# Two token groups of 32 with quarter-width tiles in an eight-core encoder layer with product-key experts

**Profiler page.** The page is one execution under the profiler, slowest core; times in us unless marked ns, Lnnn a source line. Parts: engine busy times, 40 slices in busy tenths (PEclk is TensorE's granted clock), DMA queues, the critical chain, the costliest instruction groups (busy, mean ns, idle before and its releaser), DMA issues.

```text
span 304.2 us, 3231 instructions; the slowest of 8 cores (299.5 to 304.2 us)
## 1 busy us (share of the span) xinstructions
PE 207.6 (68%) x1179; PEld 117.7 (39%) x1179; DVE 171.0 (56%) x461; ACT 52.5 (17%) x146; POOL 85.3 (28%) x90
## 2 busy tenths in 40 slices
PE   8599999999889651845652474566074665666972
PEld 8598448586736321312221232222031222222651
DVE  0882000740458489855469885557987464454563
ACT  1242000670034122100011210002211000000021
POOL 2000300400017220653231175332148223325200
PEclk9689999999999996795555588555579555555697
DMA  7999999994859999999999999999999999999961
GB/s 146 315 344 319 331 348 325 324 344 168 212 205 285 303 319 343 333 336 325 327 345 326 340 331 326 312 346 331 336 336 329 340 335 331 335 345 324 334 266 34
DMA packets 12147, 93.20 MB, mean 306 GB/s; under 512 B 1378, under 2 KB 1506, under 8 KB 2660
## 3 DMA queue, kind: packets, MB, share of 16 engines
q0 software_dynamic: 9520, 67.11, 65.7%
q1 hardware_dynamic: 2388, 25.61, 26.3%
q10 hardware_dynamic: 224, 0.28, 0.3%
HBM read 92.73 MB, written 0.26 MB: 306 GB/s over the span
## 4 chain that ended last, share of the span: by engine, by line
DMA 54%; PE 30%; DVE 8%; issue 5%; ACT 1%; POOL 1%; ACTq 0%
DMA w_place<-in_experts,expert 51%; PE psum L419 6%; PE psum L412 6%; PE psum L632 5%; PE psum L549 2%; DMA q_place<-in_x_rolled 2%; PE psum L402 2%; PE psum L461 2%; PE psum L593 1%; DVE diag L1034 1%; PE psum L425 1%; PE psum L568 1%; POOL w_place L1126 1%; DVE o_place L1024 1%; PE psum L652 1%
## 5 line engine op out<-in xcount | busy, mean ns | idle before, releaser
L632 PE MATMUL psum<-w_place,diag 128*64 128x256 f32 x512 | 103.5, 551 | 82.3 <-DVE diag L1034 82.3
L1126 POOL DMA_INDIRECT w_place<-in_experts,expert x67 | 77.0, 1150 | 147.6 <-PE psum L632 110.8
L1024 DVE SCALAR_TENSOR_TENSOR o_place<-w_place,x 128x1024 f32<-128x1024 f32 x64 | 78.3, 1223 | 49.1 <-DMA w_place<-in_experts,expert 48.9
L632 PEld LDWEIGHTS psum<-w_place,diag 128*64 128x64 f32 x512 | 42.7, 188 | 140.1 <-DVE diag L1034 120.6
L764 ACT ACTIVATE active<-hidden 128x1 f32<-128x1 f32 x64 | 13.0, 203 | 153.3 <-DVE o_place L1024 153.3
L1034 DVE TENSOR_SCALAR diag<-ident,active,gate 128x64 f32<-128x64 f32 x64 | 28.3, 442 | 17.4 <-ACT active L764 17.4
L412 PE MATMUL psum<-w_place,x_place 128*128 128x256 f32 (+1 forms) x80 | 19.8, 402 | 0.0
L419 PE MATMUL psum<-x_place,w_place 128*128 128x128 f32 (+1 forms) x80 | 19.7, 403 | 0.0
L412 PEld LDWEIGHTS psum<-w_place,x_place 128*128 128x128 f32 x80 | 15.0, 192 | 3.7 <-issue 0.2
L593 PE MATMUL psum<-q_place,o_place 128*64 128x256 f32 x128 | 14.3, 380 | 0.5 <-ACT o_place L680 0.5
L419 PEld LDWEIGHTS psum<-x_place,w_place 128*128 128x128 f32 x80 | 11.4, 191 | 7.3 <-issue 7.3
(11 more groups left out here) (157 smaller groups left out, 170.2 us busy)
## 6 DMA issues: line engine op xcount, KB each, us to landing
q_place<-in_wq SPq DMA_DIRECT2D x4, 2048.0 KB, 51.2
o_place<-in_w_out SPq DMA_DIRECT2D x1, 4096.0 KB, 47.9
w_place<-in_w_in SPq DMA_DIRECT2D x1, 3072.0 KB, 23.9
w_place<-in_w_in SPq DMA_DIRECT2D x2, 1536.0 KB, 34.1
q_place<-in_x_rolled SPq DMA_DIRECT2D x4, 512.0 KB, 10.0
w_place<-in_w_in SPq DMA_DIRECT2D x2, 1024.0 KB, 13.4
q_place<-in_late SPq DMA_DIRECT2D x1, 1317.5 KB, 28.0
w_place<-in_experts,expert POOLq DMA_INDIRECT x67, 20.4
```

Source lines behind the costliest of these rows:

```text
L632: last = nc.tensor.matmul(y_halves[CHUNK * half:CHUNK * (half + 1), i, :], diag[:, s % DIAGS, :], ring[:, s % RING, at:at + 256], start=Fa ...
L1024: nc.vector.scalar_tensor_tensor(out=products[:, s % 2, :], in0=ring[:, s % RING, 0:D], scalar=1.0, in1=x1[:, :], op0=ALU.mult, op1=ALU.mu ...
L1126: return nc.gpsimd.indirect_dma_start(out=out, out_offset=None, in_=experts, element_offset=first, in_offset=bass.IndirectOffsetOnAxis(ap= ...
```

**Old kernel.**

- time, median (range): 306.35 us (306.06 to 307.2)
- profiled execution: span of the slowest core: 304.2 us (the eight cores: 299.5 to 304.2)
- busy PE, DVE, ACT, POOL: 207.6, 171.0, 52.5, 85.3 us
- chain that ended last: DMA, PE, DVE: 54%, 30%, 8%
- HBM read, mean rate: 92.73 MB, 306 GB/s over the span
- queue q0 (gathers): 67.11 MB
- queue q1 (weights, x): 25.61 MB
- median time of a gather, issue to landing: 20.4 us

**Computes.**

```python
def hybrid_mixer(x, w_in, w_out, ...):
    h = x @ w_in
    a, bq, bk, bv, cq, ck, cv, du, dv = jnp.split(h, IN_SPLITS, axis=-1)
    ...   # pooling, chunked attention, sliding window, spatial gating
    return jnp.concatenate([y_a, y_b, y_c, y_d], axis=-1) @ w_out

def peer_ffn(x, w_q, sub_keys, expert_u, expert_v):
    q = (xt @ w_q).reshape(n_tok, PEER_HEADS, 2, D_SUBKEY)      # 8 heads, 2 x 128
    sc = jnp.einsum('thzd,hznd->thzn', q, sub_keys)             # 128 keys each
    top_v, top_i = lax.top_k(sc, PEER_TOPK)                     # 16
    ...   # 16 x 16 sums, the best 16 give e_idx and, by softmax, gate
    hidden = jnp.einsum('pd,pkd->pk', xb, expert_u[idx])
    act = jax.nn.gelu(hidden, approximate=False)
    return jnp.einsum('pk,pkd->pd', g * act, expert_v[idx])

def reference(...):
    x = layer_norm(x, ln_in_g, ln_in_b)
    x = layer_norm(ALPHA * x + hybrid_mixer(x, ...), ln1_g, ln1_b)
    return layer_norm(ALPHA * x + peer_ffn(x, ...), ln2_g, ln2_b)
```

**Patch.** The 64 own tokens are treated as two groups of 32. A group's rows lie on 128 partitions as four quarters of the columns (256 each) or four heads. One gather takes four heads of 32 tokens, so steps 0 to 31 belong to group 0 and 32 to 63 to group 1. Output projection, norm, transposes and queries are made once for each group; group 0 gets its last norm and its store in the middle of the steps. Row statistics are collected over the four quarters by one matmul with a spread copy. x(0) and the first weight group are loaded in two parts, the smaller constants move between loads, wq(3) and the keys are asked for at other points, V(tb) follows right behind the transposes of its block, and the last block's transposes stand inside K(0). Six warm matmuls after the first transposes and ten in the norm are gone; eight stand before the first transposes. Cut to its core:

```diff
+TOKENS = 32
+QUARTERS = P // TOKENS
+WIDE = D // QUARTERS
+HALF_WIDE = WIDE // 2
...
-                 (("out",), "dve"), (("x1T", 0), "act"), (("x1T", 1), "dve")])
-    jobs.extend([((what, hp), "dve" if what == "sc" else "act") for what, hp in ROUTING if what != "y"])
+                 (("out", 0), "dve"), (("x1T", 0, 0), "act"), (("x1T", 0, 1), "dve"),
+                 (("q", 0), "act"), (("qT", 0), "act"), (("sc", 0), "dve"),
+                 *[(("x1", 0, r), "act") for r in range(QUARTERS)], (("x1T", 1, 0), "act"), (("x1T", 1, 1), "act"),
+                 (("q", 2), "act"), *[(("x1", 1, r), "act") for r in range(QUARTERS)], (("ln2",), "act"),
+                 (("q", 1), "act"), (("q", 3), "act"), (("qT", 1), "act"), (("sc", 1), "dve"),
+                 (("qT", 2), "act"), (("sc", 2), "dve"), (("qT", 3), "act"), (("sc", 3), "dve"),
+                 (("y", 0), None), (("y", 1), None)])
...
-WARM_MATMULS, WARM_COLUMNS = 16, 128
-WARM_IN_X = 6
-WARM_IN_NORM = 10
+WARM_MATMULS, WARM_COLUMNS = 13, 128
+WARM_IN_STATS = 8
...
-        x1_split = in_o_place(D // 2)
-        ln2_sb = in_o_place(D).rearrange("p (i n) -> p i n", i=2)
-        x1T = in_o_place(DC * CHUNK).rearrange("p (c t) -> p c t", c=DC)
+        x1_late = in_o_place(D)
+        x1_quarters = [sb("x1_quarters", [P, WIDE])[:, :], in_o_place(WIDE)]
+        ln2_sb = in_o_place(2 * WIDE).rearrange("p (i n) -> p i n", i=2)
+        x1T = [of.rearrange("p (j r t) -> p j r t", j=2, r=QUARTERS)
+               for of in (sb("x1T", [P, DC * TOKENS])[:, :], in_o_place(DC * TOKENS))]
...
-        y_ps = psum[:, BANKS, :]
-        y_halves = psum[:, BANKS:BANKS + 2, 256:512]
-        stats_ps = psum[:, BANKS + 1, 0:6]
-        pieces_ps = psum[:, BANKS + 1, 0:24]
-
+        y_bank = JOB_AT[("y", 0)] % BANKS
+        assert JOB_AT[("y", 1)] % BANKS == y_bank + 1
+        y_of = (psum[:, BANKS:BANKS + 2, 256:256 + HALF_WIDE], psum[:, y_bank:y_bank + 2, 0:HALF_WIDE])
+        late_out_ps = psum[:, BANKS, 0:WIDE]
+        pieces_ps = psum[:, BANKS + 1, 0:12 * QUARTERS]
+        warm_ps = psum[:, BANKS, 0:P]
...
-            load_x(0)
+            def load_vb(half, done):
+                n = X_CHUNKS * GROUP
+                block_in = w_in[half * n * P:(half + 1) * n * P].rearrange("(p n) -> p n", p=P)
+                load(w_place[:, half * n:(half + 1) * n], block_in, done)
+
+            load(x_in[:, 0, 0:512], x_rolled[0:P, 0:512], x_left_loaded)
+            load(x_in[:, 0, 512:D], x_rolled[0:P, 512:D], x_loaded[0])
+            load(early[:, :], early_in, early_loaded)
+            load_vb(0, vb_left_loaded)
             load_x(1)
...
+            load(ln1_sb[:, :, :], ln1_in, ln1_loaded)
             load_wq(0)
+
+            produced(sp, ("S", 1))
+            load(keys_sb[0], keys[0], keys_loaded[0])
             load_wq(1)
 
             produced(sp, ("xT", TB - 1, 1))
             load_wq(2)
 
-            produced(sp, ("out",))
-            load(keys_sb, keys, keys_loaded)
+            evacuated(sp, ("sgu",))
+            evacuated(sp, ("pool",))
+            load_wq(3)
+
+            sp.wait_ge(late_out_done, 1)
+            load(keys_sb[1], keys[1], keys_loaded[1])
             load(spread_ln2, rows_ln2_in, rows_ln2_loaded)
 
-            sp.wait_ge(x1_ready, 1)
-            load_wq(3)
             sp.wait_ge(out_ready, 1)
-            sp.dma_start(out[:, 0:512], x1_split[0:CHUNK, :]).then_inc(stored, 16)
-            sp.wait_ge(stored, 32)
+            for half in range(2):
+                store(sp, 0, half)
+            sp.wait_ge(out_ready, 2)
+            store(sp, 1, 0)
+            sp.wait_ge(stored, 64)
 
         @block.tensor
         def _(pe):
-            opened = [0]
+            closed = [0]
...
             warm(WARM_MATMULS)
+            pe.wait_ge(x_loaded[0], 16)
+            warm(WARM_IN_STATS)
             pe.wait_ge(ident_set, 1)
-            transposed_x(0)
-            warm(WARM_IN_X)
-            transposed_x(1)
-            by_token(("V", 0), "VB", 0, GROUP)
-            transposed_x(2)
-            by_token(("V", 1), "VB", 1, GROUP)
-            transposed_x(3)
-            by_token(("V", 2), "VB", 2, GROUP)
+            for tb in range(TB - 1):
+                transposed_x(tb)
+                by_token(("V", tb), "VB", tb, GROUP)
+
+            def first_keys_b():
+                ps = open_job(("K", 0))
+                pe.wait_ge(w_loaded["KB"], 16)
+                by_column(ps[:, 0:FIRST_TOKENS], "KB", 0, slice(0, FIRST_TOKENS))
+                transposed_x(TB - 1)
+                for c in range(DC):
+                    x_chunk_ready(TB - 1, c)
+                    last = nc.tensor.matmul(ps[:, FIRST_TOKENS:T], w_view("KB")[:, c, 0:P], xT[:, c, FIRST_TOKENS:T],
+                                            start=(c == 0), stop=(c == DC - 1))
+                close(("K", 0), last)
 
             def keys_b(j):
...
+            def rows(r):
+                return slice(TOKENS * r, TOKENS * (r + 1))
+
+            def out_chunk(ps, th, c, first=False, end=False):
+                for r in range(QUARTERS):
+                    last = nc.tensor.matmul(ps[rows(r), 0:WIDE], mixT[:, c, rows(th)],
+                                            w_out_sb[:, c, r * WIDE:(r + 1) * WIDE], start=first, stop=end)
+                return last
+
+            def out_alpha(ps, th, end=False):
+                at = T - CHUNK + TOKENS * th
+                for j in range(2):
+                    for r in range(QUARTERS):
+                        last = nc.tensor.matmul(ps[rows(r), j * P:(j + 1) * P], xT[:, 2 * r + j, at:at + TOKENS],
+                                                alpha_ident, start=False, stop=end and j == 1)
+                return last
+
+            ps = open_job(("out", 0))
+            for mixer, chunks in ((("pool",), (0, 1)), (("PVC",), (4, 5)), (("sgu",), (6, 7))):
                 evacuated(pe, mixer)
                 for c in chunks:
-                    for half in range(2):
-                        nc.tensor.matmul(ps[CHUNK * half:CHUNK * (half + 1), :], mixT[:, c, :],
-                                         w_out_sb[:, c, half * 512:(half + 1) * 512], start=(c == 0), stop=False)
-            for j in range(4):
-                for half in range(2):
-                    last = nc.tensor.matmul(ps[CHUNK * half:CHUNK * (half + 1), j * P:(j + 1) * P],
-                                            xT[:, 4 * half + j, OWN], alpha_ident, start=False, stop=(j == 3))
-            close(last)
-
-            def swap_stats(n, norm):
+                    out_chunk(ps, 0, c, c == 0)
...
+            def swap_stats(n, pieces):
 
                 pe.wait_ge(stats_ready, n + 1)
-                for half in range(2):
-                    to, of = (slice(CHUNK * h, CHUNK * (h + 1)) for h in (half, 1 - half))
-                    last = nc.tensor.matmul(stats_ps[to, :], ident[of, of], stats[of, norm, 0, :],
-                                            start=True, stop=True)
-                last.then_inc(stats_swapped, 1)
-
-            swap_stats(0, LN_1)
-            for _ in range(WARM_IN_NORM):
-                nc.tensor.matmul(y_ps[:, 0:P], ident, ident, start=True, stop=True)
-            for half in range(2):
-                ps = open_job(("x1T", half))
-                pe.wait_ge(x1_ready, 1)
-                own = slice(CHUNK * half, CHUNK * (half + 1))
-                for j in range(4):
-                    last = nc.tensor.transpose(ps[:, j * CHUNK:(j + 1) * CHUNK], x1_split[own, j * P:(j + 1) * P],
-                                               ident[own, own])
-                close(last)
-
-            def whole_rows(half):
...
+            def whole_rows(th):
+                for r in range(QUARTERS):
+                    ps = open_job(("x1", th, r))
+                    close(("x1", th, r), nc.tensor.matmul(ps[:, 0:WIDE], same_token[rows(r), :],
+                                                          x1_quarters[th][rows(r), :], start=True, stop=True))
+
+            def queries(u):
+
+                ps = open_job(("q", u))
+                th, quad = divmod(u, 2)
+                for of in range(2):
+                    pe.wait_ge(wq_loaded[2 * quad + of], 16)
+                for j in range(2):
+                    evacuated(pe, ("x1T", th, j))
+                    for r in range(QUARTERS):
+                        for h in range(QUARTERS):
+                            last = nc.tensor.matmul(ps[rows(h), 0:2 * P], x1T[th][:, j, r, :],
+                                                    wq_sb[:, 2 * quad + h // 2, 2 * r + j, h % 2, :],
+                                                    start=(j + r == 0), stop=(j + r == QUARTERS))
+                close(("q", u), last)
...
+            def start_y(th):
+                pe.wait_ge(alpha4_set, 1)
+                for i in range(2):
+                    for r in range(QUARTERS):
```

(147 more changed lines are left out.)

402 lines of the change are left out of this document (207 added, 195 removed).

**Outcome.** Run time went up by 1.0%.

The changed kernel takes 309.61 us (median of 4 runs, 308.79 to 310.04), the kernel before 306.43 us (4 runs, 306.06 to 307.2). The ratio is 1.0103, with a 95% interval of 1.0083 to 1.0123: the change costs about 3.2 us. The profiled execution of the changed kernel took 309.93 us, with a span of 307.8 us on core 3, its slowest.

What follows compares the result with a forecast made beforehand. The prediction took the kernel to be bound by gathers at 335 GB/s, about 200 us from the first one on. Start 6.5, minus 2 for a nearly dry queue, plus tail 1.2 gave 5.7 us: 306.35 to 300.7 us, range 296.5 to 304.8.

Steps and rivals of the forecast that it cites:

- From the first gather on the kernel is bound by 335 GB/s: First gather to end: 67.11 MB of expert rows at 335 GB/s take about 200 us, whatever TensorE and VectorE do.
- The front saves about 4 us.: Before the first gather: fewer warm matmuls, x(0) in halves, earlier V(0), last x block hidden in K(0); about 4 us.
- Quarter tiles save 2.5 us net.: Output projection before the first gather: four quarters side by side for half the tokens, 2.5 us net of slower queries.
- The row of 0.66 us: Profile row read as eight loads of 64 columns needing 0.66 us, so small tiles may be bound by weight loads.
- The load gap at 66 to 85 us closes.: Loads around the first gather: share 0.71, 215 GB/s; the gap was to close because wq(3) is asked for earlier.
- the price of the start: First gather to go out near 81.7 instead of 88.21 us, counted as 6.5 us in the total.
- The first weighted rows stay near 101 us, and 2 us come back.: First steps: rows stay near 101 us, twelve gathers are through at 120 us, queue nearly dry; 2 us taken off.
- The early last norm of group 0 is absorbed.: Middle of the steps: group 0's last norm, 4 us, fits in the ring's slack of about 25 us.
- The tail gives 1.2 us.: Behind the last gather: the last norm's two passes and its statistics halve, about 1.2 us less.
- The other side that was named: Projection and queries save nothing; extra norm, table loads and third routing empty the ring twice: 309 us; slower had chance 0.06.

Runs made afterwards that it cites:

- the first comparison: Changed kernel, whole change, against the kernel before, on the chip of the first profiles: 309.61 against 306.43 us, ratio 1.0103.

**Why the prediction was wrong.**

The forecast was 300.7 us, 5.7 us less than before; measured was 309.61 us, 3.2 us more.

**The main cause.** Group 1's transposes, its queries (queries(2) ahead of step 0, queries(3) ahead of step 2) and its whole rows stand on TensorE's list ahead of the steps that free the ring, and part of that work runs at the lower clock. So the first weighted rows come at 107.2 instead of 100.8 us on the slowest cores, the thirteenth gather of the median core goes out at 130.2 instead of 121.0 us, and between 125 and 135 us the slowest core's DMA moves 103 GB/s instead of 328. Idle DMA below is the length of a stretch times (1 - rate / 336 GB/s), 336 being the rate of the full stretches, in the median of the cores. In the first comparison it grew from 3.1 to 6.8 us behind 95 us. On another chip it was 5.8 us behind 95 us in the changed kernel, against 0.8 us in a kernel that has only the change's new front. With that work moved behind the first steps, and nothing left out, the kernel took 300.70 instead of 305.24 us, 4.5 us less and no more than the kernel before (ratio 0.9984), and the hole was full (346 GB/s). That move changed TensorE's order and ScalarE's together, so how the 4.5 us divide between the two was not measured. Group 1's first norm was not moved; TensorE waits 3.8 us for it in either order.

**The clock's part.** With the changed order kept and 34 matmuls added that only fill TensorE's waits, queries(2) ran at full clock on cores 0 to 3, in 3.66 instead of 6.31 us. These cores then took 297.7 us, against 300.1 in the changed kernel and 295.3 with the work moved: the clock accounts for 2.4 of their 4.8 us. On cores 4 to 7 TensorE paused inside the same queries, and the kernel as a whole took 307.31 us. So the low clock is not a rival that falls away. It made about half of the delay on the cores where it can be told, by drawing out work that stood in the wrong place.

Step by step:

- **"From the first gather on the kernel is bound by 335 GB/s, so only the start, an empty queue and the tail count."** This held. The stretch from 200 to 290 us ran at 336 GB/s, and in all variants but the one with the filled waits, where two cores were late, the time followed the sum of idle DMA.
- **The front saves about 4 us.** This failed. With x and the first weights in parts, V behind each transposition and the last transposes inside K(0), and nothing else changed, the kernel took 301.26 against 301.69 us. Its output projection started no earlier (core 0: 64.4 us, before 64.6), and the median first gather stood at 84.8 us, against 85.6 before on the first chip. V(0) comes earlier only to wait for weights (idle 0.60 and 1.57 us on core 3). That the first gather of the median core still came at 81.5 us, as forecast (81.7), is a coincidence: I had counted from 88.21 us, which is the first gather of the latest core, where the median core had it at 85.6 us.
- **Quarter tiles save 2.5 us net.** This held in size, and somewhat more, though the tiles were not tried by themselves: from the kernel with the new front alone to the changed kernel, on two chips, the first gather came forward from 84.8 to 81.5 us, 3.3 us, while the output projection started at 64.4 and 64.7 us (core 0). The halved tokens, the quarters and the ten warm matmuls that are gone from the norm share in it. The six warm matmuls and x(0) in halves belong to the front above. The row of 0.66 us, from which I feared that weight loads bind, could not show that: it is the matmuls of the key scores together with their loads. The rows at clock 1.00 of the changed kernel, on another chip than its first profile (four of eight chunks in quarters, then a group's queries):

```profile
71.04 1.93 PE L611 MATMUL psum<-o_place,mixT 128*32 128x256 f32 x32
...
73.73 3.64 PE L670 MATMUL psum<-q_place,x1T 128*32 128x256 f32 x64
```

  and of the kernel with the new front alone (eight chunks in halves, then a pair's queries):

```profile
66.00 7.03 PE L573 MATMUL psum<-o_place,mixT 128*64 128x512 f32 x31
...
78.37 3.67 PE L617 MATMUL psum<-q_place,o_place 128*64 128x256 f32 x32 [0.45 <-ACT o_place L704]
```

  A chunk takes 1.93 / 4 = 0.48 us for 32 tokens in four quarters, against 7.03 / 8 = 0.88 us for 64 tokens in two halves: small weight loads did not bind. A record of 32-column weights takes 1.93 / 32 = 0.06 us, where one of 128-column weights with as many columns takes 3.69 / 16 = 0.23 us in the input projection of the kernel with the new front alone. Queries, with the same number of columns in flight, stay at 3.6 us. The Trainium skill ("TensorE: Matmul & The Clock Gate", Part 3: Packing small matmuls) describes narrow outputs placed side by side that run at once, 2.38 times as fast for three; the trace agrees in kind, since four narrow records take 0.24 us, as long as one wide one.
- **"The load gap at 66 to 85 us closes."** This failed, and with it the price of the start. The gap has only moved: with wq(3) asked for earlier all loads are through at about 79 us, and then the queues hold nothing until the gathers go out. In the median of the cores idle DMA at 66 to 75 us fell from 3.0 to 0.1 us, and at 75 to 84 us it rose from 1.4 to 5.6 us (126 GB/s instead of 283). The first gather also runs alone for 2.75 us before the second. So a first gather 3.3 us earlier made idle DMA before 95 us only 7.7 - 6.3 = 1.4 us less than with the new front alone, and in the first comparison it was 8.9 instead of 7.8 us, 1.1 us more. The sum had 6.5 us for this term.
- **"The first weighted rows stay near 101 us, and 2 us come back."** This failed. The danger was named, but it was sized at 2 us where it measured 5.8 - 0.8 = 5.0 us. I had added the new work up but neither followed it along TensorE's list nor given it the lower clock: the first step waits for all that stands ahead of it, and the ring passes that delay on to the ninth and the thirteenth gather.
- **The early last norm of group 0 is absorbed.** This held: its passes stand at 207 to 211 us, and the DMA runs at 340 GB/s around them. First and last of its operations on VectorE, and the stretch, changed kernel, core 3:

```profile
206.91 0.33 DVE L1180 BATCH_NORM_STATS2 stats<-psum 128x6 f32<-128x128 f32 x1
...
210.13 0.48 DVE L1041 SCALAR_TENSOR_TENSOR x_quarters<-x_quarters,std,o_place 128x256 f32<-128x256 f32 x1
```

```profile
200.00:225.00 25.00, 7.01 (x98) 4.06 (x98) 19.43 (x71) 6.79 (x13) 5.76 (x6) 0.50 0.99 340
```

- **The tail gives 1.2 us.** This held: from the issue of the last gather to the end the median core took 21.6 us, against 22.7 with the new front alone.

The terms as measured against the new front alone give 1.4 - 5.0 + 1.1 = -2.5 us, slower; the changed kernel lost 4.0 us against it (305.24 against 301.26, on two chips), so 1.5 us of that comparison stay unexplained. In the first comparison the same terms are -1.1 - 3.7 + 0.9 = -3.9 us, where 3.2 us were lost (309.61 against 306.43). On the other chip the changed kernel lost 4.0 us against the kernel before (305.24 against 301.25).

**The rival: the clock ahead of the first gather.** In the first profile of the changed kernel the granted clock fell to 0.81 in stretches between 27 and 75 us on all eight cores, and its first gather was 3.7 us later than on the other chip. This dip did not make the change slow: on the other chip the clock was 1.00 at 27 to 48 us, and the ratio was 1.012 instead of 1.010.

**The other side that was named** ("projection and queries save nothing, and the extra norm, its table loads and the third routing empty the ring twice: 309 us") hit the number, but by a way that is half wrong: the projection did save its time, and the queue ran low once, at 125 to 135 us. Its words on half clock came true for group 1's queries alone.

**What to carry to other kernels.**

When work is split so that its first part comes out sooner, follow the second part along the in-order list of each engine: where it stands ahead of the operation that frees the first buffers, the gain turns into a hole one ring length later, here 5 us at 130 us for 3.3 us at 82. Such work is also drawn out by the lower clock where the engine has waited ahead of it. Price an earlier start by the idle time of the bound resource that it removes (here 1.4 us), not by the microseconds by which an instruction moved, and see that something is left to load while the start is awaited. Take baselines from the median core as well as from the slowest, and look at each die: the slowest core hid what keeping the clock up had given to the other four.

**What the runs showed of the hardware.**

- The same program had a granted clock of 0.86 to 0.88 at 27 to 48 us on all eight cores of one chip, with stretches at 0.81, and 1.00 on another, where it was 4.4 us faster (305.24 against 309.61 us). The kernel before differed by 5.2 us between the two chips (301.25 against 306.43), with its clock at 1.00 in that stretch on the first chip too. The Trainium skill ("TensorE: Matmul & The Clock Gate", Part 1, Seeing it yourself) tells of a current limiter that takes a die to 13/16 of its clock, 81.2%, once three of its cores run dense matmuls. The level agrees with the 0.81 seen; but eight cores with dense matmuls did not bring it about at 27 to 48 us in the changed kernel on the other chip or in the kernel before on the first.
- In most profiles TensorE paused inside the queries that run while the first gathers go out, for 0.2 to 1.8 us at a time, with nothing in the profile to wait for, and on the four cores of one die only. In the kernel before, these were cores 0 to 3, whose last 96 query records took 13.3 to 15.8 us, against 10.6 us on cores 4 to 7. In the changed kernel they were cores 0 to 3 on the first chip (queries(2) took 7.4 to 8.1 us) and cores 4 to 7 on the other (7.3 to 8.2 us). The longest, twice 1.79 us in one group of queries, came with the filled waits. There was none in the kernel that asks for the last query weights, wq(3), together with the first gathers, where the queries began only at 93 us or later. The cause stays open.
- Idle DMA is not caught up: with group 1's work moved back, asking for wq(3) together with the first gathers gave 4.6 us more of idle queue and made the kernel 5.1 us slower (305.77 against 300.70 us, on two chips), with the first gather where it was.
